# Norm 1's second half inside the q tile loop, a split moved to GpSimd, and a new order of weight chunks

## The chip, the cores and the metric

The kernel runs as one program on the eight NeuronCores of one Trainium2 chip (two dies of four cores), with the same instructions and different data on every core. The metric is device time in microseconds of the slowest core. Three runs of the kernel before gave a median of 1102.26 us (1100.27 to 1104.25).

## The reference, cut to what matters

One layer of a hybrid backbone; context and latent tokens share the weights. Every core has 1280 token columns: 256 "p" (prompt), 512 "s" and 512 "o". The o columns are the other half of a latent request; only their k and v are needed here, not their q. The model dimension of 1024 is kept as eight tiles of 128 partitions, tokens along the free dimension.

```
x += 1/2 * gate1 * SwiGLU_1(RMSNorm(x) * (1 + scale1) + shift1)
u  = RMSNorm(x) * (1 + scale2) + shift2            # "norm 1" in the kernel
P  = u @ w_in                                      # q, k, v, z, conv branch, gates, decay rows
yA = W_a( B * conv3(C * x_a) )
yB = W_dn( RMSNorm_head(o_fwd + o_bwd) * SiLU(z) ) # gated DeltaNet, 8 heads, two directions
x += gate2 * W_o( sigmoid(g_A) * yA + sigmoid(g_B) * yB )
x += 1/2 * gate3 * SwiGLU_2(RMSNorm(x) * (1 + scale3) + shift3)   # "norm 2" ahead of it
```

q, k and v go through a convolution of width 3 along the tokens and a SiLU; q and k are then normalized per head. The decay of each head comes from a softplus of 16 columns of P and a cumulative sum.

## The kernel before, in words

The engines' programs are written out by hand, one block per engine: tensor (PE), scalar (ACT), vector (DVE), gpsimd (POOL) and sync (SP, which only issues DMAs). Each runs in its written order, and semaphores named by what was done (`u_done`, `pa_dve`, ...) tie them together. A wait holds up all that stands behind it on its engine.

The stages in order: norm 0 and first SwiGLU (PE lines L437 and L458), norm 1, the q, k, v stage (L514 for the p and s columns, called "f", L504 for o), eight heads of the DeltaNet, in whose gaps PE does the other projections as "fills" (L625), the tail of output projections (L416, L839, L885), norm 2, second SwiGLU, final norm.

**Norm 1.** For each part of the columns ACT squares eight tiles (L902), PE sums the squares over partitions with a matmul by ones (`norm_sum`, L410), ACT turns the sum into a reciprocal root by a logarithm and an exponential (L908, L910), DVE multiplies x by scale and root (`normed`, L1257), and ACT adds the shift and writes the bf16 tile (`apply`, L915). DVE and ACT alternate through two buffers. The o part is last. All of it is ahead of the q, k, v stage in the order of ACT and DVE; on PE the last two sums of o stand ahead of the first q tile.

**The q, k, v stage.** 24 tiles: 0 to 7 q (f columns only), 8 to 15 k, 16 to 23 v. PE fills a PSUM pair per tile; ACT writes the centre tap of the convolution (`qkv_mid`, L986); DVE adds the left tap (L1382), an edge correction (L1385), the right tap (L1392) and the edge subtraction (L1395); ACT does SiLU (`qkv_silu`, L992) and for q and k the square (`qkv_square`, L1000). ACT's order at step i is mid of tile i, SiLU of tile i-1, mid of the o part of tile i (from tile 8), square of tile i-1. For the q tiles PE may be three tiles ahead (three PSUM pairs).

**Decay rows.** Between the tiles: PE multiplies the 32 row columns (`row_columns`), DVE copies them out, ACT and DVE do sigmoid, softplus, decay; PE makes cumulative sums; behind tile 19 DVE forms the exponents Q4 and splits them into three bf16 parts (L1581 to L1589); PE transposes these (`row_turn`, L568) at steps 21 and 22, and SP spreads them over the stacks for the heads.

**The ring of weight chunks.** Big weights come through four ring slots, in one fixed list of chunks. POOL issues them (`load_to`, L1686); chunk n waits until the user of chunk n-4 has finished. During head h a head's chunk `cxab` (conv branch, first used by the fill "C0" at the head's start), `zg` of the head before (first used after `first_r`) and `ada` (used in merge level 5) are needed. Before, POOL issues all three at the head's start: zg(h-1), ada(10+h), cxab(h+1). In each merge level POOL also resets parts of an identity tile (L1753), which waits for PE's matmuls of that level.

**Norm 2.** PE's last two sums of the p part stand ahead of the first unit of the second SwiGLU (`gu_unit`). ACT does the parts in turn as in norm 1, here s and then p, and then the SiLU of each unit (L947); DVE multiplies by the up half (L1280), which frees the unit's PSUM pair for the third unit behind it.

Of the kernel before, what the change touches and what calls it, by code (L numbers as in the profile page):

```python
# [16 lines left out]
NT = 8  # L17
# [45 lines left out]
def build_nc(final):  # L63
# [31 lines left out]
    with ExitStack() as es:  # L95
# [201 lines left out]
        pos_act, pos_dve = sig("pos_act"), sig("pos_dve")  # L297
        const, stacked = sig("constants_set"), sig("stacks_set")
# [57 lines left out]
        for h in range(H):  # L356
            add_chunk(("cxab", h), w_cxab[h], 4096, (f_mm, (h, "B1")))
            if h > 0:
                add_chunk(("zg", h - 1), w_zg[h - 1], 2048, (f_mm, (h, "G1")))
            add_chunk(("ada", 10 + h), w_ada[10 + h], 4096, (f_mm, (h, "D")))  # L360
# [30 lines left out]
        def _(e):  # L391
# [48 lines left out]
            def down(l, k):  # L440
                segs = SEGS[l]
                last = len(UNITS[l])
                for m in range(8 * len(segs)):
                    seg, j = segs[m // 8], m % 8
                    if l == 0 and j >= 5:
                        q.wait_ge(*loaded(("dn", j)))
                        w = slot(("dn", j))
                    else:
                        q.wait_ge(*ld_dn[j].at(l))
                        w = wdn[l][j]  # L450
                    if m < 6:
                        by, ft = UNITS[l][last - 3 + m // 2]
                        q.wait_ge(*hm.at((l, ft, by)))
                    else:
                        q.wait_ge(*xup.at((k, (m - 6) % 8, segs[(m - 6) // 8])))
                    for ft in range(NFT):
                        q.wait_ge(*hm.at((l, ft, seg)))
                        i = e.matmul(down_bank(m)[:, 0:WIDE[seg]], lhsT=w[:, ft * 128:(ft + 1) * 128], rhs=hTs[l][:, ft, SPAN[seg]],  # L458
                                     start=(ft == 0), stop=(ft == NFT - 1))
                    i.then_inc(*dn_mm.up((l, j, seg)))  # L460
                    sums_beside(k + 1, segs, m)
                norm_sum(k + 1, segs[-1], 6)
                norm_sum(k + 1, segs[-1], 7)
# [92 lines left out]
            def row_turn(n):  # L556

                q.wait_ge(*row_dve.at("lo"))
# [12 lines left out]
            for i in range(24):  # L571
                q.wait_ge(*loaded(("qkv", i // 4)))
                qkv_unit(i, "f")
                if 3 <= i < 19:
                    square_sum(i - 3)
                if i >= 8:
                    qkv_unit(i, "o")
                if i in (1, 5):
                    row_columns(i // 5)
                elif i == 12:  # L580
                    row_sums()
                elif i == 21:
                    row_turn(0)
                    row_turn(1)
                elif i == 22:
                    row_turn(2)
# [301 lines left out]
            norm_sum(2, "p", 6)  # L888
            norm_sum(2, "p", 7)
            for n in range(len(UNITS[1])):  # L890
                gu_unit(1, n)
            down(1, 2)


        @block.scalar
        def _(e):
# [20 lines left out]
            def norm(k, segs):  # L917
# [13 lines left out]
                if k < 3:  # L931
                    for j in range(NT):
                        apply(k, segs[-1], j)
# [44 lines left out]
            norm(1, SEGS[0])  # L978
# [32 lines left out]
            for i in range(25):  # L1011
# [4 lines left out]
                if 8 <= i < 24:  # L1016
                    qkv_mid(i, "o")
                if 1 <= i < 17:
                    qkv_square(i - 1)
                if i == 8:  # L1020
# [6 lines left out]
                elif i == 14:  # L1027
# [191 lines left out]
        def _(e):  # L1219
# [42 lines left out]
            def update_and_norm(k, segs):  # L1262
# [10 lines left out]
                for j in range(NT):  # L1273
# [95 lines left out]
            update_and_norm(0, SEGS[0])  # L1369
# [179 lines left out]
            for i in range(24):  # L1549
# [3 lines left out]
                if i == 6:  # L1553
# [4 lines left out]
                elif i == 9:  # L1558
# [3 lines left out]
                elif i == 13:  # L1562
# [5 lines left out]
                elif i == 19:  # L1568
# [10 lines left out]

                    q.wait_ge(*row_dve.at("py"))  # L1580
                    e.tensor_copy(out=fsv[:, :, :, 0, :], in_=Q4).then_inc(*row_dve.up("hi"))  # L1581
                    q.wait_ge(*row_dve.at("hi"))
                    e.tensor_tensor(out=T1, in0=Q4, in1=fsv[:, :, :, 0, :], op=ALU.subtract).then_inc(*row_dve.up("rest"))
                    q.wait_ge(*row_dve.at("rest"))
                    e.tensor_copy(out=fsv[:, :, :, 1, :], in_=T1).then_inc(*row_dve.up("mid"))
                    q.wait_ge(*row_dve.at("mid"))
                    e.tensor_tensor(out=T1, in0=T1, in1=fsv[:, :, :, 1, :], op=ALU.subtract).then_inc(*row_dve.up("rest2"))
                    q.wait_ge(*row_dve.at("rest2"))
                    e.tensor_copy(out=fsv[:, :, :, 2, :], in_=T1).then_inc(*row_dve.up("lo"))  # L1589
# [84 lines left out]
        def _(e):  # L1674
# [54 lines left out]
            for d in range(2):  # L1729
                e.tensor_copy(out=Mh[:, 8 * d:8 * d + 8, :], in_=over(identb, 8)).then_inc(*aside.up((0, d, 1)))  # L1730
            q.wait_ge(*pa_dve.at((23, "o", "conv")))
            state(0)
            state(1)
            for h in range(H):
                load_to(chunk_of[("cxab", h + 1) if h < 7 else ("zg", 7)] + 1)
# [13 lines left out]
                for lv in range(1, 6):  # L1749
                    for d in range(2):  # L1750
# [211 lines left out]
```

## Time and profile before

| what | value |
|---|---|
| runs, median (range) | 1102.26 us (1100.27 to 1104.25) |
| profiled execution, own time | 1104.57 us |
| its span on the slowest core (core 2) | 1103.0 us |
| spans of the eight cores | 1088.7 to 1103.0 us |
| PE busy | 982.1 us, 89% |
| DVE busy | 583.3 us, 53% |
| ACT busy | 516.7 us, 47% |
| POOL busy | 155.0 us, 14% |

The span runs from the first to the last instruction; the execution's own time is 1.6 us longer. Times in a timeline are microseconds from the span's start. In a timeline row stand start, length, engine, line, operation, output and inputs, how many instructions were merged, and in brackets the idle time ahead with what ended it. A length overlaps the next start a little, since engines are pipelined; so a step is best read from start to start.

### The profile page before, as it was taken

To read this page: it belongs to the slowest core of one execution; us is meant where nothing else is said; L and a number is where in the kernel's file an instruction comes from. 1 tells how busy PE (TensorE), PEld (TensorE's weight loads), DVE (VectorE), ACT (ScalarE), POOL (GpSimd) and SP (SyncE) were. 2 spreads that over 40 slices of the span, in tenths; PEclk is the share of its full clock that TensorE was granted. 3 is DMA by queue.
4 is the path that set the end of the run, shared out by engine and by line. 5 is a ranking of instruction groups with operands and counts; after the bars stand their busy time and mean duration, and the time that the engine had idled before them with its cause. 6 is when DMAs were issued, how large, how long until landed. Compare 5 with 4: busy or idle time off the path is not lost.

```text
span 1103.0 us, 23769 instructions; the slowest of 8 cores (1088.7 to 1103.0 us)
## 1 busy us (share of the span) xinstructions
PE 982.1 (89%) x8677; PEld 602.6 (55%) x8750; DVE 583.3 (53%) x1154; ACT 516.7 (47%) x923; POOL 155.0 (14%) x289
## 2 busy tenths in 40 slices
PE   1399999999999899788898898998987899999997
PEld 0265555554654555456666566566664555566546
DVE  4354221211223878856888878888884555222114
ACT  3263111111334889666777777777772126111112
POOL 1200010000001000024233241332320000100000
PEclk9999999999999999869999999999999999999999
DMA  8992989742114620052360642624509756996003
GB/s 156 173 206 34 166 138 161 124 86 39 73 44 79 100 55 1 3 84 40 71 106 17 105 68 56 108 41 80 93 14 157 148 131 107 163 171 114 1 1 115
DMA packets 29408, 100.03 MB, mean 91 GB/s; under 512 B 5680, under 2 KB 13456, under 8 KB 21616
## 3 DMA queue, kind: packets, MB, share of 16 engines
q0 software_dynamic: 15664, 83.04, 44.4%
q1 hardware_dynamic: 13632, 15.47, 4.4%
q8 instruction: 73, 1.20, 0.5%
q14 instruction: 39, 0.32, 0.1%
HBM read 168.56 MB, written 9.44 MB: 161 GB/s over the span
## 4 chain that ended last, share of the span: by engine, by line
PE 70%; DVE 10%; ACT 8%; issue 7%; DMA 3%; DVEq 0%; ACTq 0%; SPq 0%; POOLq 0%
PE ps L437 28%; PE ps L458 14%; PE ps L625 8%; DVE t_scra L1392 2%; PE ps L416 2%; PE ps L692 2%; PE ps L839 2%; DMA t_ring<-w_gu 2%; PE ps L702 2%; PE ps L410 1%; DVE t_scra L1382 1%; PE ps L514 1%; PE ps L885 1%; PE ps L662 1%; DVE t_xT L1499 1%
## 5 line engine op out<-in xcount | busy, mean ns | idle before, releaser
L437 PE MATMUL ps<-t_uF,t_ring 128*128 128x512 bf16 (+1 forms) x1381 | 232.0, 327 | 6.9 <-DMA t_ring<-w_gu 5.0
L437 PEld LDWEIGHTS ps<-t_uF,t_ring 128*128 128x128 bf16 x1408 | 137.9, 98 | 99.9 <-issue 9.2
L1280 DVE TENSOR_TENSOR t_arena<-t_scrb,ps 128x512 bf16<-128x512 bf16 (+1 forms) x110 | 63.5, 580 | 230.0 <-PE ps L437 216.8
L947 ACT ACTIVATE t_scrb<-ps 128x512 bf16<-128x512 f32 (+1 forms) x110 | 56.0, 511 | 218.9 <-PE ps L437 218.8
L625 PE MATMUL ps<-t_uF,t_ring 128*128 128x384 bf16 x736 | 138.3, 332 | 3.8 <-DVE t_scra L1392 1.6
L458 PE MATMUL ps<-t_arena 128*128 128x512 bf16 (+1 forms) x672 | 119.5, 334 | 0.5
L1248 DVE SCALAR_TENSOR_TENSOR t_xT<-ps,t_modx,t_xT 128x512 f32<-128x512 f32 (+1 forms) x56 | 35.6, 636 | 131.0 <-PE ps L458 120.7
L1114 ACT ACTIVATE t_xT<-ps 128x384 bf16<-128x384 f32 (+2 forms) x264 | 96.8, 479 | 17.0 <-PE ps L710 13.6
L458 PEld LDWEIGHTS ps<-t_arena 128*128 128x128 bf16 x682 | 66.7, 98 | 50.2
L902 ACT ACTIVATE t_uF<-t_xT 128x512 bf16<-128x512 f32 (+1 forms) x64 | 32.2, 519 | 131.7 <-DVE t_xT L1248 122.5
L625 PEld LDWEIGHTS ps<-t_uF,t_ring 128*128 128x128 bf16 x736 | 67.7, 99 | 47.9 <-issue 11.5
L437 PE MATMUL ps<-t_uO,t_ring 128*128 128x512 bf16 x347 | 77.8, 379 | 0.3
L1499 DVE TENSOR_TENSOR t_xT<-ps,t_cb 128x384 bf16<-128x384 f32 x144 | 64.9, 505 | 18.4 <-PE ps L692 17.8
L514 PE MATMUL ps<-t_uF,t_ring 128*128 128x256 bf16 (+1 forms) x378 | 68.9, 337 | 6.4 <-DVE t_scra L1392 5.9
L1753 POOL COPY t_xT<-t_cb 128x192 bf16<-128x192 bf16 (+2 forms) x120 | 39.2, 365 | 188.8 <-PE ps L710 188.8
L514 PEld LDWEIGHTS ps<-t_uF,t_ring 128*128 128x128 bf16 x384 | 37.7, 100 | 37.3 <-issue 12.0
L437 PEld LDWEIGHTS ps<-t_uO,t_ring 128*128 128x128 bf16 x352 | 34.4, 98 | 38.4
L692 PE MATMUL ps<-t_xT 128*128 128x64 bf16 x768 | 36.8, 193 | 17.3 <-ACT t_xT L1114 12.4
L1686 POOL DMA_DIRECT2D t_ring<-w_gu x22 | 11.7, 532 | 280.0 <-PE ps L437 215.0
L1473 DVE TENSOR_TENSOR t_xT<-ps,t_arena 128x512 bf16<-128x512 f32 x56 | 36.4, 685 | 25.1 <-ACT t_arena L1100 25.1
L410 PE MATMUL ps<-t_uF,t_cb 128*128 128x256 bf16 (+1 forms) x63 | 20.5, 351 | 26.8 <-ACT t_uF L902 26.6
L692 PEld LDWEIGHTS ps<-t_xT 128*128 128x128 bf16 x768 | 29.2, 97 | 24.9 <-issue 24.6
(238 smaller groups left out, 1525.8 us busy)
## 6 DMA issues: line engine op xcount, KB each, us to landing
t_ring<-w_gu POOLq DMA_DIRECT2D x22, 1024.0 KB, 13.2
t_ring<-w_ada POOLq DMA_DIRECT2D x18, 1024.0 KB, 14.2
t_arena<-w_down POOLq DMA_DIRECT2D x13, 704.0 KB, 17.0
t_ring<-w_cxab POOLq DMA_DIRECT2D x8, 1024.0 KB, 18.3
t_ring<-w_qkv POOLq DMA_DIRECT2D x6, 1024.0 KB, 9.7
t_ring<-w_zg POOLq DMA_DIRECT2D x8, 512.0 KB, 6.9
x_s<-t_xT SPq DMA_DIRECT2D x8, 384.0 KB, 2.3
t_xT<-x_s SPq DMA_DIRECT2D x8, 384.0 KB, 14.2
```

What stands on the lines that cost most here:

```text
L437: i = e.matmul(ps[:, m * 512:m * 512 + WIDE[seg]], lhsT=r[:, o:o + 128], rhs=u_of(c, seg), start=(c == 0), stop=(c == 7))
L458: i = e.matmul(down_bank(m)[:, 0:WIDE[seg]], lhsT=w[:, ft * 128:(ft + 1) * 128], rhs=hTs[l][:, ft, SPAN[seg]], start=(ft == 0), stop=(ft = ...
L514: m_ = e.matmul(ps[:, s:s + w], lhsT=r[:, o + c * 128:o + (c + 1) * 128], rhs=uF[:, c, s:s + w], start=(c == 0), stop=(c == 7))
L625: m_ = e.matmul(b[:, 0:384], lhsT=r[:, part * 1024 + c * 128:part * 1024 + (c + 1) * 128], rhs=uF[:, c, cols], start=(c == 0), stop=(c == 7))
L692: i = e.matmul(bank(2 * d + lv % 2)[:, (s % 8) * 64:(s % 8 + 1) * 64], lhsT=Yh[:, s, :], rhs=blocks1(Rm, s, MERGE[lv], dir_of(s)), start=T ...
L947: e.activation(out=scrb[ft % 2][:, SPAN[seg]], in_=gu_pair(l, n)[:, 0:WIDE[seg]], func=AF.Silu).then_inc(*sg.up((l, ft, seg)))
L1114: i = e.activation(out=blocks(dst[:, s0:s1, :], b, 1 - k if turned else k), in_=ps[:, o:o + n * 64].rearrange("p (t n b) -> p t n b", t=n, ...
L1248: e.scalar_tensor_tensor(out=xT[:, j, c], in0=ps[:, 0:WIDE[seg]], scalar=modx[:, 24 + k * 8 + j, w:w + 1], in1=xT[:, j, c], op0=ALU.mult, ...
L1280: e.tensor_tensor(out=hTs[l][:, ft, SPAN[seg]], in0=scrb[ft % 2][:, SPAN[seg]], in1=gu_pair(l, n)[:, 512:512 + WIDE[seg]], op=ALU.mult).th ...
L1473: e.tensor_tensor(out=out, in0=ps, in1=dx, op=ALU.mult).then_inc(*ya_dve.up((h, b, g, a)))
L1499: i = e.tensor_tensor(out=blocks(Mh[:, s0:s1, :], b, k), in0=bank(2 * d + lv % 2)[:, o:o + n * 64].rearrange("p (t n b) -> p t n b", t=n, ...
L1753: i = e.tensor_copy(out=stale(Mh[:, s0:s1, :], MERGE[lv], k), in_=stale(over(identb, s1 - s0), MERGE[lv], k))
```

## The change: what it does

Four edits. (1) Norm 1 of the o part no longer stands ahead of the q, k, v stage: DVE does the product for o tile i behind the taps of q tile i, ACT the scaling of o tile i at step i between SiLU and square, and PE's last two sums of o come behind the first q tile. A new argument, `ahead`, makes `norm` and `update_and_norm` leave out their last loop, over the o tiles. The steps of the decay rows move back by one to three tiles. (2) The split of the decay rows into three bf16 parts goes from DVE to POOL. (3) In the ring's list zg(h-1) now stands ahead of cxab(h); POOL issues only ada at a head's start, and zg and cxab for the next head at merge level 4; in head 7 zg(7) goes out with ada at the start, and the first conv_out chunk at level 4. (4) Norm 2's last two sums come behind the first unit of the second SwiGLU.

```diff
@@ chunks
         for h in range(H):
-            add_chunk(("cxab", h), w_cxab[h], 4096, (f_mm, (h, "B1")))
             if h > 0:
                 add_chunk(("zg", h - 1), w_zg[h - 1], 2048, (f_mm, (h, "G1")))
+            add_chunk(("cxab", h), w_cxab[h], 4096, (f_mm, (h, "B1")))
             add_chunk(("ada", 10 + h), w_ada[10 + h], 4096, (f_mm, (h, "D")))
@@ tensor, down
-                norm_sum(k + 1, segs[-1], 6)
-                norm_sum(k + 1, segs[-1], 7)
+                if l:
+                    norm_sum(k + 1, segs[-1], 6)
+                    norm_sum(k + 1, segs[-1], 7)
@@ tensor, row_turn
-                q.wait_ge(*row_dve.at("lo"))
+                q.wait_ge(*split.at("lo"))
@@ tensor, q k v loop
                 qkv_unit(i, "f")
+                if i == 0:
+                    norm_sum(1, "o", 6)
+                    norm_sum(1, "o", 7)
                 if 3 <= i < 19:
                     square_sum(i - 3)
                 if i >= 8:
                     qkv_unit(i, "o")
-                if i in (1, 5):
-                    row_columns(i // 5)
-                elif i == 12:
+                if i in (1, 8):
+                    row_columns(i // 8)
+                elif i == 13:
                     row_sums()
@@ tensor, second SwiGLU
-            norm_sum(2, "p", 6)
-            norm_sum(2, "p", 7)
             for n in range(len(UNITS[1])):
                 gu_unit(1, n)
+                if n == 0:
+                    norm_sum(2, "p", 6)
+                    norm_sum(2, "p", 7)
@@ scalar
-            norm(1, SEGS[0])
+            norm(1, SEGS[0], True)
...
                     qkv_silu(i - 1)
                 if 8 <= i < 24:
                     qkv_mid(i, "o")
+                elif i < 8:
+                    apply(1, "o", i)
                 if 1 <= i < 17:
                     qkv_square(i - 1)
-                if i == 8:
+                if i == 10:
                     q.wait_ge(*row_dve.at("dt"))
...
-                elif i == 14:
+                elif i == 15:
                     q.wait_ge(*row_dve.at("tg"))
@@ vector
-            update_and_norm(0, SEGS[0])
+            update_and_norm(0, SEGS[0], True)
...
                 qkv_taps(i, "f")
                 if i >= 8:
                     qkv_taps(i, "o")
-                if i == 6:
+                else:
+                    normed(1, "o", i)
+                if i == 9:
                     q.wait_ge(*row_mm.at("rp"))
...
-                elif i == 9:
+                elif i == 11:
                     q.wait_ge(*row_act.at("sp"))
...
-                elif i == 13:
+                elif i == 14:
                     q.wait_ge(*row_mm.at("cum"))
...
-                    q.wait_ge(*row_dve.at("py"))
-                    e.tensor_copy(out=fsv[:, :, :, 0, :], in_=Q4).then_inc(*row_dve.up("hi"))
...
-                    e.tensor_copy(out=fsv[:, :, :, 2, :], in_=T1).then_inc(*row_dve.up("lo"))
@@ gpsimd, behind the identity copies, ahead of the state loads
+            q.wait_ge(*row_dve.at("py"))
+            e.tensor_copy(out=fsv[:, :, :, 0, :], in_=Q4).then_inc(*split.up("hi"))
+            q.wait_ge(*split.at("hi"))
+            e.tensor_tensor(out=T1, in0=Q4, in1=fsv[:, :, :, 0, :], op=ALU.subtract).then_inc(*split.up("rest"))
+            q.wait_ge(*split.at("rest"))
+            e.tensor_copy(out=fsv[:, :, :, 1, :], in_=T1).then_inc(*split.up("mid"))
+            q.wait_ge(*split.at("mid"))
+            e.tensor_tensor(out=T1, in0=T1, in1=fsv[:, :, :, 1, :], op=ALU.subtract).then_inc(*split.up("rest2"))
+            q.wait_ge(*split.at("rest2"))
+            e.tensor_copy(out=fsv[:, :, :, 2, :], in_=T1).then_inc(*split.up("lo"))
             q.wait_ge(*pa_dve.at((23, "o", "conv")))
...
-                load_to(chunk_of[("cxab", h + 1) if h < 7 else ("zg", 7)] + 1)
+                load_to(chunk_of[("ada", 10 + h) if h < 7 else ("zg", 7)] + 1)
...
                 for lv in range(1, 6):
+                    if lv == 4:
+                        load_to(chunk_of[("cxab", h + 1) if h < 7 else ("conv_out", 0)] + 1)
                     for d in range(2):
```

## Rows read from the trace of the kernel before

**Rows 1.** The page, chain that ended last: shares of the span by engine.

```profile
PE 70%; DVE 10%; ACT 8%; issue 7%; DMA 3%; DVEq 0%; ACTq 0%; SPq 0%; POOLq 0%
```

**Rows 2.** Table of stretches: length; PE, PEld, DVE, ACT, POOL busy; PE clock, DMA share, GB/s.

```profile
358.30:381.80 23.50, 19.43 (x167) 12.05 (x168) 18.55 (x33) 19.20 (x24) 1.58 (x3) 0.93 0.54 90
```

**Rows 3.** Timeline of ACT, 340 to 400 us.

```profile
348.90 0.89 ACT L915 ACTIVATE t_uF<-t_scra,t_mod 128x256 bf16<-128x256 f32 x2
349.69 0.67 ACT L908 ACTIVATE t_rstd<-ps,t_mx 128x512 f32<-128x512 f32 x1
350.45 0.63 ACT L910 ACTIVATE t_rstd<-t_rstd 128x512 f32<-128x512 f32 x1
352.03 1.38 ACT L915 ACTIVATE t_uO<-t_scra,t_mod 128x512 bf16<-128x512 f32 x2 [0.95 <-DVE t_scra L1257]
...
358.33 1.67 ACT L986 ACTIVATE t_scra<-ps,t_PT 128x768 f32<-128x768 f32 x2
...
364.17 0.84 ACT L1000 ACTIVATE t_arena<-t_arena 128x768 bf16<-128x768 bf16 x1
364.92 0.88 ACT L986 ACTIVATE t_scra<-ps,t_PT 128x768 f32<-128x768 f32 x1
...
381.83 0.90 ACT L986 ACTIVATE t_scra<-ps,t_PT 128x768 f32<-128x768 f32 x1 [0.49 <-PE ps L514]
```

**Rows 4.** Timeline of DVE, 335 to 400 us.

```profile
351.19 1.42 DVE L1257 SCALAR_TENSOR_TENSOR t_scra<-t_xT,t_modx,t_rstd 128x512 f32<-128x512 f32 x2 [2.13 <-ACT t_rstd L910]
...
359.32 1.02 DVE L1382 SCALAR_TENSOR_TENSOR t_scra<-ps,t_PT,t_scra 128x767 f32<-128x767 f32 x1 [1.71 <-ACT t_scra L986]
...
361.77 1.01 DVE L1382 SCALAR_TENSOR_TENSOR t_scra<-ps,t_PT,t_scra 128x767 f32<-128x767 f32 x1
```

**Rows 5.** Timeline of PE, 335 to 400 us.

```profile
347.25 0.59 PE L410 MATMUL ps<-t_uO,t_cb 128*128 128x512 bf16 x2
...
349.58 5.36 PE L514 MATMUL ps<-t_uF,t_ring 128*128 128x512 bf16 x31
...
361.71 4.43 PE L514 MATMUL ps<-t_uF,t_ring 128*128 128x512 bf16 x16 [2.96 <-DVE t_scra L1392]
```

**Rows 6.** Timelines of DVE, then of PE, 398 to 480 us.

```profile
444.98 0.49 DVE L1581 CAST t_arena<-t_arena 128x640 bf16<-128x640 f32 x1
...
458.16 1.02 DVE L1382 SCALAR_TENSOR_TENSOR t_scra<-ps,t_PT,t_scra 128x767 f32<-128x767 f32 x1
...
448.89 1.27 PE L568 MATMUL ps<-t_cb,t_arena 128*96 128x128 bf16 x10 [3.89 <-DVE t_arena L1589]
450.83 4.69 PE L514 MATMUL ps<-t_uF,t_ring 128*128 128x512 bf16 x16 [0.67 <-DVE t_scra L1392]
```

**Rows 7.** Groups of instructions on POOL, shapes apart; count, busy us, mean ns, idle before.

```profile
L1753 POOL COPY t_xT<-t_cb 128x192 bf16<-128x192 bf16 x40 | 18.3, 458 | 188.8 <-PE ps L710 188.8
L1741 POOL TENSOR_TENSOR t_xT<-t_cb,t_xT 128x512 bf16<-128x512 bf16 x16 | 18.1, 1148 | 22.5 <-DVE t_xT L1473 22.5
```

**Rows 8.** Timelines of POOL, then of PE, end of head 2.

```profile
589.59 0.87 POOL L1753 COPY t_xT<-t_cb 128x192 bf16<-128x192 bf16 x3 [3.70 <-PE ps L710]
...
605.93 1.46 PE L625 MATMUL ps<-t_uF,t_ring 128*128 128x384 bf16 x8
```

**Rows 9.** DMA issues 603 to 608 us: count, KB each, us from issue to landing.

```profile
t_ring<-w_ada POOLq DMA_DIRECT2D x1, 1024.0 KB, 14.1
t_ring<-w_cxab POOLq DMA_DIRECT2D x1, 1024.0 KB, 18.7
```

**Rows 10.** Timeline of PE, 805 to 850 us.

```profile
837.06 4.44 PE L416 MATMUL ps<-t_arena,t_ring 128*128 128x512 bf16 x16 [2.46 <-DMA t_ring<-w_conv_out]
```

**Rows 11.** Timelines of ACT, then of DVE, 893 to 945 us.

```profile
918.01 1.38 ACT L915 ACTIVATE t_uF<-t_scra,t_mod 128x512 bf16<-128x512 f32 x2
...
927.50 1.28 DVE L1280 TENSOR_TENSOR t_arena<-t_scrb,ps 128x512 bf16<-128x512 bf16 x2 [2.68 <-PE ps L437]
930.95 0.69 DVE L1280 TENSOR_TENSOR t_arena<-t_scrb,ps 128x512 bf16<-128x512 bf16 x1 [2.17 <-PE ps L437]
```

More of the change, by code:

```diff
@@ L297, in build_nc @@
         pos_act, pos_dve = sig("pos_act"), sig("pos_dve")
+        split = sig("rows_split")
         const, stacked = sig("constants_set"), sig("stacks_set")
@@ L915, in apply, with norm @@
                 e.activation(out=u_of(j, seg), in_=scr[j % 2][:, c], func=AF.Identity, bias=mod[:, col, w:w + 1]).then_inc(*u_done.up((k, j, seg)))
-            def norm(k, segs):
+            def norm(k, segs, ahead=False):
                 for j in range(NT):
@@ L930, in norm @@
                     rstd_of(k, seg)
-                if k < 3:
+                if k < 3 and not ahead:
                     for j in range(NT):
@@ L1260, in normed, with update_and_norm @@
                     e.scalar_tensor_tensor(out=xT[:, j, c], in0=xT[:, j, c], scalar=PT[:, 96 + j:97 + j], in1=rstd[:, c], op0=ALU.mult, op1=ALU.mult).then_inc(*yt_done.up((j, seg)))
-            def update_and_norm(k, segs):
+            def update_and_norm(k, segs, ahead=False):
                 for m in range(8):
@@ L1272, in update_and_norm @@
                             x_update(k, segs, 8 * n + j + 2)
-                for j in range(NT):
+                for j in range(0 if ahead else NT):
                     normed(k + 1, segs[-1], j)
@@ L1578, in _ @@
                     e.tensor_tensor(out=Q4[:, :, 3, :], in0=LK, in1=GC, op=ALU.subtract).then_inc(*row_dve.up("py"))
-                    q.wait_ge(*row_dve.at("py"))
-                    e.tensor_copy(out=fsv[:, :, :, 0, :], in_=Q4).then_inc(*row_dve.up("hi"))
[L1582 to L1588, printed above, removed]
-                    e.tensor_copy(out=fsv[:, :, :, 2, :], in_=T1).then_inc(*row_dve.up("lo"))
             q.wait_ge(*ld_c[5].at(0))
```

## The prediction

> **What bounds the kernel now.** I read the chain of waits first. Over the whole span it is mostly TensorE (PE) [rows 1], so most of the kernel is matmul after matmul. The change touches the stretches where PE is not the whole chain, so I went to the q, k, v stage in the table of stretches: from 358.3 to 381.8 us, the first eight q tiles, ScalarE (ACT) is busy 19.20 of 23.50 us and VectorE (DVE) 18.55 [rows 2]. All three engines are nearly full there, because they overlap.
>
> The timelines show how. For one q tile ACT does the centre tap ("mid", L986), SiLU (L992) and square (L1000); DVE does four tap instructions that start with L1382. DVE works on tile i while ACT does the SiLU and square of tile i-1. Eight tiles take from the first mid at 358.33 to the ninth at 381.83: 23.50 us, 2.94 a tile [rows 3].
>
> Ahead of that, from 350 to 358 us, ACT and DVE scale the eight "o" tiles of norm 1 in turn [rows 3, 4], while PE is three q tiles ahead and then stops for 2.96 us [rows 5]. The tile behind that stop takes PE 4.43 us instead of 2.77 (16/31 of 5.36 [rows 5]), and the granted clock of the stretch is 0.93 [rows 2]: behind this stop PE ran near the lower of its two levels, 1.2 instead of 2.4 GHz. That is the stall the main edit addresses.
>
> **The main edit: the scalings go into the q loop.** The order of the two queues decides. On ACT: mid(i), SiLU(i-1), scaling(i), square(i-1), mid(i+1). On DVE: taps(i), then the product of scaling i. ACT's scaling(i) waits for DVE's product(i); that stands behind taps(i), which wait for mid(i); and mid(i+1) is queued on ACT behind scaling(i). So a closed round forms: every tile goes through both engines one after the other, and the overlap is gone.
>
> The price of a round, start to start:
> - mid to taps: 358.33 to 359.32, 0.99 [rows 3, 4]
> - taps to the next DVE instruction: 359.32 to 361.77, 2.45 [rows 4]
> - product to ACT's scaling: 351.19 to 352.03, 0.84 [rows 3, 4]
> - scaling to the next ACT instruction: half of 1.38, about 0.65 [rows 3]
> - square to the next mid: 364.17 to 364.92, 0.75 [rows 3]
>
> That is 5.68 us. The first tile has no square: 4.93. SiLU(i-1), and once its table load, run while DVE is on the taps. From the first mid to the ninth: 4.93 + 7 x 5.68 = 44.7 us, against 23.5: **+21.2**.
>
> What comes back is the earlier start. PE no longer waits for the last squares: it goes from the sums at 347.25 [rows 5] straight to q tile 0, whose last chunk needs the last p scaling on ACT (348.90 + 0.89 = 349.79 [rows 3]). After that, one 512 and eight 256 matmuls, some 1.1 us (31 took 5.36 [rows 5]), then the two moved sums, 0.4, and on ACT logarithm and exponential as from 349.69 to 351.08 [rows 3]. The first mid starts at about 352.8, not 358.33: **-5.5**. Net **+15.7**. PE does not bind: a q tile costs it 2.8 us, and even 4.69, as the tile after its long stop took [rows 6], is under 5.68. But it idles in each round and may enter tile 8 at the low clock, and tile 8's "o" half can't start until the last scaling. PE was level with ACT there before as well; I take 0, bounds 0 and 3 us. From tile 8 on the order of ACT and DVE is the old one, and the three are so evenly loaded that nothing is made up. The decay rows' steps move by one to three tiles together with their readers; ACT does the same table loads, so 0. The row matmuls three tiles later free a ring slot later, but the chunk for it comes some eight tiles ahead of use.
>
> **The split on POOL.** On DVE the five instructions run from 444.98 to about 448.5, when the last one (L1589) releases PE's row transposes, which have waited 3.89 us and start at 448.89 [rows 6]. On POOL nothing is queued ahead of them; behind them are state loads that wait for the last taps anyway. POOL took 1148 ns for a two-input operation on 512 elements [rows 7]: 1.44 for 640. Its copies cost between half that rate (0.72) and that of a segmented one, 458 ns for 192 [rows 7] (1.5). Five instructions: 3 x 0.72 + 2 x 1.44 = 5.0 as the low end, 3 x 1.5 and f32 at twice the rate, 10.3, as the high end; with 0.1 between them I take 6, near the low end, since the arrays are plain rows. Then DVE is free 3.5 us sooner, but the transposes come 2.5 us later. PE, cold from the wait, does transposes (1.27) and tile 22 (4.69) [rows 6]: 6.1 + 1.3 + 4.7 = 12.1 us behind the split's start at 444.9; mid, then taps at 458.1, where before they began at 458.16 [rows 6]. Tile 23 comes 0.4 later, as PE is now what it waits for. **+0.4**, bounds -0.6 and +4.3.
> Against this move speaks the Trainium skill, GPSIMD Engine Reference, "Engine selection": elementwise work belongs on VectorE, GpSimd is about twice slower with two inputs. This trace agrees in kind (1148 ns for 512 elements on POOL). By that rule alone, with twice DVE's 3.5 us, the step would cost about 1.5 us.
>
> **Ring order.** The zg and cxab chunks for the next head are issued when POOL has finished level 3's copies. For head 2 that is 589.59 + 0.87 = 590.46, and the next head needs cxab at 605.93: 15.5 us [rows 8], and within half a microsecond of that in the other heads. Landing is bounded by the pair zg, ada issued back to back now: the same 1.5 MB land 0.6 (from the first issue to the second) + 14.1 = 14.7 us after the first issue [rows 9]. It just fits: 0, upper bound some tenths in each of seven heads, 3 us. POOL is idle between the copies of two levels, which hides the two issues of about 0.55 us.
> What it gains is at the end: conv_out's first chunk is issued in head 7 instead of after it. PE waits 2.46 us for it now, and the 16 matmuls behind took 4.44 us [rows 10], as after the stop above, instead of 2.77. **-4.1**; low bound -2.5, if the clock falls anyway.
>
> **Norm 2's last sums** go behind the first gate/up unit. That unit's first half still ends with ACT's last s scaling at 919.4 [rows 11], so the sums run at about 921.5 and ACT's logarithm starts 2.6 us later. DVE's first product moves from 927.50 to 930.1 and PE's fourth unit, which needs it, to 930.75. Before, that unit began when the third ended, about 930.85 [rows 11]. **0**, bounds -0.1 and +1.9, a clock drop in the new wait of 2 us (4.69 against 2.77).
>
> **Sum:** 15.7 + 0.4 + 0 - 4.1 + 0 = +12.0 us. The profiled execution took 1104.57, 2.3 above the median of the runs, so about 1116.6 for a profile like it and 1102.3 + 12.0 = **1114.3** for the median.
>
> **Rivals.**
> - *The scalings overlap after all* (the other side: faster). If ACT's scaling did not hold up mid(i+1), a tile would cost ACT its mid, SiLU, square and scaling, 0.8 + 0.8 + 0.8 + 0.65 = 3.2 us; eight of them from 352.8 end at 378.4, 3.4 us ahead of 381.83; with -4.1 and +0.4 about 1095. It decides where the product of tile i is done before ACT reaches it, that is, if DVE did it ahead of taps(i). The listed order speaks against it. 5%.
> - *Partial overlap*, a round of about 4.3 us (SiLU and square hidden, transfers shorter): +9 in the stage less 5.5 and 4.1: no change, about 1102. 3%.
> - *cxab is late in every head*: if the pair lands as late as cxab does now, 18.7 us after its issue, third in its queue [rows 9], it is about 3.8 us late seven times: +27, 1141. For it: the margin is about 0.8 us. Against: two chunks are ahead of it now, one then. Full size 4%; a few tenths a head, 1116 to 1118, 14%.
> - *The split holds PE up* (f32 on POOL at the high end): 1118 to 1119. 10%.
>
> **How the numbers follow.** The forecast has 64%. All cases but the first two rivals are slower. A measurement of this kernel tells 0.3%, about 3 us, from no change. Faster 5%; same 3%, the partial overlap; slower 92%. For the range: rounds shorter by 0.3 us (-2), the split at its low end and the median of after as far below its profile as now give 1109; the split's high end, the cold entry into tile 8 and late cxab chunks in part give 1122.
>
> **What would show it.** In the profile after: ACT's mids (line of qkv_mid) 5.7 us apart for tiles 0 to 7, each ended by a DVE product and ACT's scaling; PE idle for DVE's taps some 3 us in each round; the first mid about 5.5 us sooner after PE's last down matmul. The transposes wait for POOL. No wait for conv_out; C0 of heads 1 to 7 without a DMA wait. The forecast is wrong if the mids stay 3 us apart, or if PE waits for cxab in the heads.

## The result and the profile after

The kernel got slower: 1138.0 us (median of 5 runs, 1136.5 to 1139.5) against 1103.6 (1100.3 to 1105.2) beside it, a ratio of 1.0312 with an interval of 1.029 to 1.0334. That is +34.4 us where +12.0 was forecast. The sign was right, the size was not: the forecast lay below the whole of what was measured, and its range (1109 to 1122) did not hold it. Some executions of either kernel run several per cent longer, with the cores of one die at a lower granted clock; they are left out of the ratios.

Where it went, in stretches between the same PE instructions (the first weight load of each). A length is the difference of two medians, each over the times of that instruction on the eight cores; the end of a head's solve is taken at L726 of the kernel before:

| stretch | before | after | more |
|---|---|---|---|
| norm 1's last down matmul to q tile 0 | 2.7 | 0.4 | -2.3 |
| q tile 0 to tile 8's "o" half | 32.2 | 47.2 | +15.0 |
| tile 8 to tile 16 | 37.8 | 41.0 | +3.2 |
| tile 16 to the row transposes | 29.3 | 32.1 | +2.8 |
| transposes to C0 of head 0 | 13.7 | 11.9 | -1.8 |
| C0 to the end of head 0's solve | 50.2 | 48.4 | -1.8 |
| heads 1 to 7, solve to solve | 310.2 | 326.3 | **+16.1** |
| tail to the first gate/up unit | 89.5 | 85.4 | -4.1 |
| first to ninth gate/up unit | 22.1 | 26.9 | **+4.8** |

Everything else is equal within 0.4 us. The two bold rows are not in the forecast, and the last two rows hold two edits each, as is shown further down. The profile shown below is that of the slowest core (span 1135.1 us); its shares [rows 1] hardly change:

```profile
PE 70%; DVE 9%; ACT 9%; issue 8%; DMA 2%; POOL 1%; DVEq 0%; ACTq 0%; SPq 0%; POOLq 0%
```

**The q stage** does what the forecast says. The timeline of ACT (answers to [rows 3]; in brackets the idle time ahead and what ended it):

```profile
353.55 0.88 ACT L992 ACTIVATE t_scra<-ps,t_PT 128x768 f32<-128x768 f32 x1
357.84 0.72 ACT L921 ACTIVATE t_uO<-t_scra,t_mod 128x512 bf16<-128x512 f32 x1 [3.40 <-DVE t_scra L1265]
358.46 0.88 ACT L992 ACTIVATE t_scra<-ps,t_PT 128x768 f32<-128x768 f32 x1
...
368.37 0.72 ACT L921 ACTIVATE t_uO<-t_scra,t_mod 128x512 bf16<-128x512 f32 x1 [2.66 <-DVE t_scra L1265]
369.00 0.83 ACT L1006 ACTIVATE t_scrb<-t_arena 128x768 bf16<-128x768 bf16 x1
369.73 0.88 ACT L992 ACTIVATE t_scra<-ps,t_PT 128x768 f32<-128x768 f32 x1
...
398.21 0.88 ACT L992 ACTIVATE t_scra<-ps,t_PT 128x768 f32<-128x768 f32 x1
```

L992 is the mid, L921 the scaling, L1265 DVE's product. ACT stands still 2.66 us in a round, for DVE's product; the ninth mid starts 44.66 us behind the first (forecast 44.7).

**The split** on POOL, its first and last instruction, and PE's transposes behind it (answers to [rows 6]):

```profile
462.12 0.72 POOL L1731 CAST t_arena<-t_arena 128x640 bf16<-128x640 f32 x1 [46.61 <-DVE t_arena L1588]
...
466.91 0.72 POOL L1739 CAST t_arena<-t_arena 128x640 bf16<-128x640 f32 x1
```

```profile
468.10 1.27 PE L570 MATMUL ps<-t_cb,t_arena 128*96 128x128 bf16 x10 [6.00 <-POOL t_arena L1739]
```

It takes 5.5 us (forecast 6), PE waits 6.00 us instead of 3.89.

**The heads** show what was not expected. No fill waits for cxab: its transfer lands 12.0 us after its issue. But PE stops, in the middle of a run of matmuls, for nothing that a semaphore shows ("issue"). PE's timeline in heads 1, 2, 3, 6 and 7:

```profile
566.92 0.85 PE L622 MATMUL ps<-t_scb,t_ring 128*128 128x2 bf16 x28 [2.02 <-issue]
...
611.98 0.79 PE L622 MATMUL ps<-t_scb,t_ring 128*128 128x2 bf16 x26
615.80 0.29 PE L622 MATMUL ps<-t_scb,t_ring 128*128 128x2 bf16 x6 [3.03 <-issue]
616.53 2.73 PE L630 MATMUL ps<-t_uF,t_ring 128*128 128x384 bf16 x8
...
664.58 0.37 PE L755 MATMUL ps<-t_arena,t_xT 128*128 128x128 bf16 x2 [2.39 <-issue]
...
803.16 0.29 PE L715 MATMUL ps<-t_xT 128*128 128x64 bf16 x4 [2.06 <-issue]
...
851.66 0.69 PE L622 MATMUL ps<-t_scb,t_ring 128*128 128x2 bf16 x21 [1.90 <-issue]
```

The D fill (L622) is 32 equal matmuls on one loaded chunk; in head 2 it breaks off after 26 of them for 3 us. The fill behind the stop (L630, eight matmuls) takes 2.73 us instead of 1.46, as PE comes back at the lower of its clock's two levels for a while (granted clock 0.79 from 616 to 624 us). POOL had issued the transfers shortly before, and the DMA queues of the next two stretches (packets, MB, share of the 16 engines) tell what they did to another queue:

```profile
604.92 0.59 POOL L1685 DMA_DIRECT2D t_ring<-w_zg  x1
605.51 0.54 POOL L1685 DMA_DIRECT2D t_ring<-w_cxab  x1
```

From 607.4 to 613.4 us:

```profile
q0 software_dynamic: 215, 1.11, 99.1%
q1 hardware_dynamic: 31, 0.02, 1.3%
```

From 613.4 to 614.6 us:

```profile
q0 software_dynamic: 24, 0.20, 82.7%
q8 instruction: 1, 0.02, 5.0%
q1 hardware_dynamic: 22, 0.01, 4.6%
```

q8 is PE's instruction stream. Over the span it moves 73 packets, 1.20 MB, 16 KB each (a block, from here on), and PE executes 8,750 weight loads with a matmul each (8,677 of these are recorded on this core) and 1,354 waits and the like, 258 a packet. For 6 us no packet of it moves beside the 215 of zg and cxab (q1 holds SP's small transfers); one is moved from 613.5 to 614.5, and 1.3 us later PE runs on.

PE's records can be counted against the packets: take the instructions executed when a packet begins, less 256 for each packet moved until then. In heads 1 to 7 of the kernel before that is 161 to 296. For the packet behind level 4's issue it is 348 to 398 in heads 1 to 7 of the changed kernel, and it never goes beyond. On both of these cores 73 matmuls lack a record. The six cores with every record are exact: there the count is 204 to 355 in the kernel before, and all 31 stops of 0.8 us or more in the heads of the changed kernel begin at one and the same count, 443, taken without the late packet; so do the stops in e1, e5 and e7. On all cores PE goes on 1.2 to 1.8 us after that packet has ended. The kernel before has no such stop. PE ran out of instructions.

**The tail** has no wait for conv_out any more (answer to [rows 10], the first conv_out unit):

```profile
868.28 2.76 PE L417 MATMUL ps<-t_arena,t_ring 128*128 128x512 bf16 x16
```

**Norm 2** (answers to [rows 11]; ACT, DVE, then PE):

```profile
947.91 1.39 ACT L921 ACTIVATE t_uF<-t_scra,t_mod 128x512 bf16<-128x512 f32 x2
...
951.86 0.47 ACT L914 ACTIVATE t_rstd<-ps,t_mx 128x256 f32<-128x256 f32 x1 [2.56 <-PE ps L411]
```

```profile
960.08 1.28 DVE L1288 TENSOR_TENSOR t_arena<-t_scrb,ps 128x512 bf16<-128x512 bf16 x2 [2.69 <-ACT t_scrb L953]
```

```profile
949.44 2.10 PE L438 MATMUL ps<-t_uF,t_ring 128*128 128x512 bf16 x9 [0.29 <-ACT t_uF L921]
951.38 0.38 PE L411 MATMUL ps<-t_uF,t_cb 128*128 128x256 bf16 x2
...
961.03 11.21 PE L438 MATMUL ps<-t_uF,t_ring 128*128 128x256 bf16 x69 [2.36 <-DVE t_arena L1288]
```

ACT's logarithm comes 2.56 us behind its last scaling, as forecast (2.6). But PE reaches the fourth unit 9.4 us behind that scaling (949.30 to 958.67), not 11.5, and waits 2.36 us for DVE's product.

### The profile page after: what moved, and what is told of

The parts are those of the page before. It is cut to its first block, busy times and chain, and to the rows that moved or that the text cites. A ratio compares the mean times of both kernels' runs of the same rounds, so it can differ in the third digit from the quotient of the medians.

```text
span 1135.1 us, 23777 instructions; the slowest of 8 cores (1121.8 to 1135.1 us)
## 1 busy us (share of the span) xinstructions
PE 986.6 (87%) x8677; PEld 604.2 (53%) x8750; DVE 580.3 (51%) x1149; ACT 516.6 (46%) x923; POOL 159.3 (14%) x294
## 4 chain that ended last, share of the span: by engine, by line
PE 70%; DVE 9%; ACT 9%; issue 8%; DMA 2%; POOL 1%; DVEq 0%; ACTq 0%; SPq 0%; POOLq 0%
PE ps L438 26%; PE ps L459 13%; PE ps L630 10%; DVE t_scra L1400 2%; PE ps L516 2%; PE ps L417 2%; DMA t_ring<-w_gu 2%; PE ps L697 2%; PE ps L844 2%; PE ps L707 1%; PE ps L411 1%; PE ps L715 1%; PE ps L890 1%; ACT t_xT L1122 1%; ACT t_scra L992 1%
## 5 line engine op out<-in xcount | busy, mean ns | idle before, releaser
L438 PE MATMUL ps<-t_uF,t_ring 128*128 128x512 bf16 (+1 forms) x1381 | 233.6, 328 | 10.2 <-DMA t_ring<-w_gu 5.0
L438 PEld LDWEIGHTS ps<-t_uF,t_ring 128*128 128x128 bf16 x1408 | 138.5, 99 | 104.0 <-issue 12.8
L630 PE MATMUL ps<-t_uF,t_ring 128*128 128x384 bf16 x736 | 142.5, 339 | 3.6 <-ACT t_arena L1064 1.1
L630 PEld LDWEIGHTS ps<-t_uF,t_ring 128*128 128x128 bf16 x736 | 69.3, 101 | 49.6 <-issue 14.4
L459 PEld LDWEIGHTS ps<-t_arena 128*128 128x128 bf16 x682 | 66.7, 98 | 50.2
L908 ACT ACTIVATE t_uF<-t_xT 128x512 bf16<-128x512 f32 (+1 forms) x64 | 32.2, 519 | 131.7 <-DVE t_xT L1256 122.4
L516 PE MATMUL ps<-t_uF,t_ring 128*128 128x512 bf16 (+1 forms) x378 | 72.6, 347 | 7.1 <-DVE t_scra L1400 5.9
L516 PEld LDWEIGHTS ps<-t_uF,t_ring 128*128 128x128 bf16 x384 | 38.4, 103 | 40.9 <-issue 18.3
L1390 DVE SCALAR_TENSOR_TENSOR t_scra<-ps,t_PT,t_scra 128x767 f32<-128x767 f32 (+1 forms) x40 | 36.2, 906 | 32.0 <-ACT t_scra L992 32.0
## 6 DMA issues: line engine op xcount, KB each, us to landing
t_ring<-w_cxab POOLq DMA_DIRECT2D x8, 1024.0 KB, 11.9
t_xT<-x_s SPq DMA_DIRECT2D x8, 384.0 KB, 12.8
```

The costliest lines, as they stand in the source:

```text
L438: i = e.matmul(ps[:, m * 512:m * 512 + WIDE[seg]], lhsT=r[:, o:o + 128], rhs=u_of(c, seg), start=(c == 0), stop=(c == 7))
L516: m_ = e.matmul(ps[:, s:s + w], lhsT=r[:, o + c * 128:o + (c + 1) * 128], rhs=uF[:, c, s:s + w], start=(c == 0), stop=(c == 7))
L630: m_ = e.matmul(b[:, 0:384], lhsT=r[:, part * 1024 + c * 128:part * 1024 + (c + 1) * 128], rhs=uF[:, c, cols], start=(c == 0), stop=(c == 7))
L1390: e.scalar_tensor_tensor(out=dst[:, 1:n], in0=src[:, 0:n - 1], scalar=w0, in1=dst[:, 1:n], op0=ALU.mult, op1=ALU.add).then_inc(*s_.up((*ke ...
```

## The experiments

Each is compared with the kernel before on the same chip. "More" is the ratio less 1, times the median of before beside it. The losses by heads (solve to solve, difference of the medians of the eight cores, us) stand together here, as several experiments are read by them:

| kernel | MB issued in level 4 | h1 | h2 | h3 | h4 | h5 | h6 | h7 | sum |
|---|---|---|---|---|---|---|---|---|---|
| changed kernel | 1.5 | 2.0 | 3.7 | 4.6 | 2.2 | 1.1 | 0.4 | 2.1 | 16.1 |
| e1, ring edit alone | 1.5 | 2.3 | 2.7 | 4.8 | 1.2 | 0.7 | 1.3 | 2.9 | 16.0 |
| e2, all but the ring edit | 0 | 0.1 | -0.3 | 0.0 | 0.6 | -0.1 | -0.1 | 0.0 | 0.2 |
| e5, half a block more | 1.5 | 1.5 | 1.4 | 0.9 | 2.2 | 2.5 | 3.6 | 0.7 | 12.8 |
| e6, one block more | 1.5 | 2.6 | 3.7 | 3.8 | 2.2 | 0.9 | 0.4 | 2.5 | 16.1 |
| e7, zg at the head's start | 1.0 | 1.7 | 3.0 | 3.2 | 0.7 | 0.2 | -0.1 | 2.4 | 11.2 |
| e11, half of cxab | 0.5 | 0.6 | -0.2 | 0.0 | -0.2 | 0.1 | -0.1 | 2.5 | 2.7 |

Head 7 loads conv_out there in all of them but e2 (1 MB). The sums 16.3 and 11.8 in the expectations of e11 are the same losses as means of the cores.

**e1_ring: the ring edit alone.**

```diff
-            add_chunk(("cxab", h), w_cxab[h], 4096, (f_mm, (h, "B1")))
             if h > 0:
                 add_chunk(("zg", h - 1), w_zg[h - 1], 2048, (f_mm, (h, "G1")))
+            add_chunk(("cxab", h), w_cxab[h], 4096, (f_mm, (h, "B1")))
...
-                load_to(chunk_of[("cxab", h + 1) if h < 7 else ("zg", 7)] + 1)
+                load_to(chunk_of[("ada", 10 + h) if h < 7 else ("zg", 7)] + 1)
+                    if lv == 4:
+                        load_to(chunk_of[("cxab", h + 1) if h < 7 else ("conv_out", 0)] + 1)
```

> The kernel before with the ring order and the issue in merge level 4 alone; scalings, split and norm 2 as before. Theory (PE runs out of instructions): the trace of the changed kernel shows PE stopping 2 to 3 us in most heads with no semaphore behind it, while zg and cxab load; if the ring edit causes that by itself, the heads lose about 16 us here too, and the earlier conv_out gives back some 4: about 1103.6 + 12 = 1115 us, and D's line shows 4 to 7 us of idle time put down to issue. Rival (the heads lose only because the scalings or the split shifted ACT, DVE and POOL against PE): no stops, and only the 4 us of conv_out: about 1099.5.

Ratio 1.0150 (1.0131 to 1.0168), 16.5 us more. The D fill, on the core shown for the changed kernel:

```profile
L617 PE MATMUL ps<-t_scb,t_ring 128*128 128x2 bf16 x256 | 8.0, 163 | 5.2 <-issue 5.2
```

In the kernel before this line has no idle time over 0.3 us on any core. The theory holds and the rival (1099.5) falls. It is more than the 12 forecast for it: the tail and the gate/up units behind it gave back 3.3 us and not 4 (medians of the cores), and the time is that of the slowest core, while the stops differ from core to core.

**e2_noring: all but the ring edit.**

```diff
+            add_chunk(("cxab", h), w_cxab[h], 4096, (f_mm, (h, "B1")))
             if h > 0:
                 add_chunk(("zg", h - 1), w_zg[h - 1], 2048, (f_mm, (h, "G1")))
-            add_chunk(("cxab", h), w_cxab[h], 4096, (f_mm, (h, "B1")))
...
-                    if lv == 4:
-                        load_to(chunk_of[("cxab", h + 1) if h < 7 else ("conv_out", 0)] + 1)
```

> The changed kernel with the ring order and the issue of before; scalings, split and norm 2 changed. Theory: the heads come back (-16), conv_out's stall too (+4): about 1138 - 12 = 1126 us, no idle time over 1 us put down to issue on PE. Rival (the heads' loss comes from the other edits): the stops stay, about 1138 + 4 = 1142.

Ratio 1.0142 (1.0122 to 1.0163), 15.7 us more; the heads are back to their old lengths. The theory's direction holds, its 1126 was too high: within the full change the ring edit costs 34.4 - 15.7 = 18.7 us.

**e3_scal: the q stage's edit alone.**

```diff
                 qkv_taps(i, "f")
                 if i >= 8:
                     qkv_taps(i, "o")
+                else:
+                    normed(1, "o", i)
```

with ACT's scaling, the two sums and the decay row steps as in the change.

> The kernel before with the q stage's edit alone (scalings one by one behind the conv taps, norm 1's last two sums behind the first tile, decay row steps moved). The forecast's term for it is +15.7 us, the round of 5.68 us in each of eight tiles: 1119 us, first to ninth mid 44.7 us. Rival (part of the 16.4 us seen in the profile comes from the other edits, or is given back later): 1110 or less.

Ratio 1.0144 (1.0126 to 1.0163), 15.9 us more: the forecast's term of 15.7, alone.

**e4_ahead: the same, with the product ahead of the taps.**

```diff
+                if i < 8:
+                    normed(1, "o", i)
                 qkv_taps(i, "f")
                 if i >= 8:
                     qkv_taps(i, "o")
-                else:
-                    normed(1, "o", i)
```

> As e3, but DVE does the product of scaling i ahead of taps i instead of behind them; ACT's order is unchanged. If the closed round (ACT's scaling waits for a product that stands behind the taps) is what costs the time, the product is now done before the mid ends, a tile costs ACT its mid, SiLU, square and scaling, some 3.1 to 3.3 us, and first to ninth mid is 25 to 27 us: 3 to 5 us faster than the kernel before, about 1099 to 1101. Rival (the interleaving itself costs, by table switches or by the work added to two nearly full engines): the round stays over 4.5 us and the kernel is slower than before by 5 us or more.

Ratio 1.0009 (0.9999 to 1.0019): no change. The round is gone, mids are 3.1 us apart and the ninth comes 27.4 us behind the first; ACT's timeline has no wait for the product left:

```profile
362.69 0.89 ACT L990 ACTIVATE t_scra<-ps,t_PT 128x768 f32<-128x768 f32 x1
363.71 0.84 ACT L996 ACTIVATE t_arena<-t_scra 128x768 bf16<-128x768 f32 x1
364.46 0.71 ACT L919 ACTIVATE t_uO<-t_scra,t_mod 128x512 bf16<-128x512 f32 x1
365.07 0.83 ACT L1004 ACTIVATE t_arena<-t_arena 128x768 bf16<-128x768 bf16 x1
365.81 0.88 ACT L990 ACTIVATE t_scra<-ps,t_PT 128x768 f32<-128x768 f32 x1
```

So the closed round made the 15.9 us: one statement moved by four lines is worth 15 of them. The 3 to 5 us better than before that were expected did not come: the lead of 1.9 us at tile 8 was gone when the row transposes began. A likely reason, not shown by a run: ACT and DVE are as full as they were, and the scalings they took along are the same work.

**e5_pad128 and e6_pad256: PE's instruction stream moved by half a block and by a whole one.**

```diff
-                for t in range(n):
+                for t in list(range(n)) + [t % 6 for t in range(8 if i < 8 else 0)]:
```

That is e5; in e6 the 8 after the second "range(" is 16.

> The changed kernel with 64 one-column matmuls of the square sums done twice over the first eight q tiles (same operands, same columns; 128 more PE instructions, ahead of all heads, where PE idles 2.7 us a round). Theory (PE waits for the next block of its instruction stream, which queues behind zg and cxab): PE's instruction queue moves 16 KB packets, one for each 256 PE instructions, and a head has about 1,245, so a block's end moves by 35 instructions from head to head; that is why the loss over the kernel before goes by heads (h1 to h7: 2.0, 3.7, 4.6, 2.2, 1.0, 0.4, 2.1 us, median of the cores). Half a block more ahead of the heads shifts this pattern by 3.7 heads: small losses in h1 to h3 (about 1.6, 0.6, 1.5), large ones in h5 to h7 (2.6, 4.0, 3.8); the total stays near 1138. Rival (the stop hangs on what the head computes or on the writes into the weight buffers, whatever the place in PE's instruction stream): the pattern stays, h2 and h3 the largest, h5 and h6 the smallest.

> As e5 with 128 matmuls more, 256 PE instructions, one whole block: the place of the block ends in each head is that of the changed kernel. Theory: its pattern again, h2 and h3 the largest (3.7, 4.6), h5 and h6 the smallest (1.0, 0.4); about 1138 to 1139 us. Rival (the added matmuls themselves shift the heads against the transfers): the same change as in e5, twice as far.

Ratios 1.0331 (1.0314 to 1.0349) and 1.0302 (1.0275 to 1.033): both as slow as the changed kernel. The table tells them apart. With half a block the losses are small in h1 to h3 and large in h5 and h6, the reverse of before; with a whole block the old pattern is back, within 0.9 us in each head. What a head loses hangs on where the end of an instruction block falls in it, and the rival (what the head computes) falls. Two things came out otherwise: h7 lost 0.7 us instead of 3.8, and head 0, which had lost nothing, lost 5.7 (C0 to the end of its solve 54.1 us against 48.4 in the changed kernel). For h7 the other transfer in that head, 1 MB of conv_out, may be why; that was not tried apart.

**e7_zgstart: 1 MB instead of 1.5 in level 4.**

```diff
-                load_to(chunk_of[("ada", 10 + h) if h < 7 else ("zg", 7)] + 1)
+                load_to(chunk_of[("zg", h)] + 1)
```

> The changed kernel with zg issued at the head's start, together with ada, so that only cxab (1.0 of the 1.5 MB) is issued in level 4; the ring order is that of the change. Theory: the block of instructions queues behind two thirds of the bytes; its transfer began 6.4 us behind in the worst head and would begin some 2 us sooner, a stop of 3.2 us shrinks to about 1.2, and the heads lose 5 to 8 us instead of 16: 1127 to 1131 us. Rival (any issue in level 4 stops PE, however long the burst): still about 1138.

1128.3 us, ratio 1.0239 (1.0222 to 1.0257): within the theory's 1127 to 1131, and the rival's 1138 falls. The heads' loss went down less than thought (16.1 to 11.2, not to 5 to 8), so the hit of the time is in part luck.

**e8_norm2: norm 2's two sums alone.**

```diff
-            norm_sum(2, "p", 6)
-            norm_sum(2, "p", 7)
             for n in range(len(UNITS[1])):
                 gu_unit(1, n)
+                if n == 0:
+                    norm_sum(2, "p", 6)
+                    norm_sum(2, "p", 7)
```

> The kernel before with norm 2's last two sums behind the first gate/up unit, and nothing else changed. The forecast's term is 0 (bounds -0.1 and +1.9). In the changed kernel PE waited 2.4 us for DVE's first product ahead of the fourth unit and the stretch from the second to the fourth unit took 2.7 us longer, the next five 0.8 to 1.6. Theory: that belongs to this edit alone and the kernel gets 2 to 4 us slower, about 1105. Rival (it needs the earlier conv_out, which keeps PE at its high clock in the first unit): within 1 us of before.

Ratio 1.0029 (1.0015 to 1.0042), 3.2 us more: the theory. PE's timeline, from the sums on, has the changed kernel's wait to the hundredth:

```profile
919.26 0.38 PE L410 MATMUL ps<-t_uF,t_cb 128*128 128x256 bf16 x2
919.48 7.07 PE L437 MATMUL ps<-t_uF,t_ring 128*128 128x512 bf16 x32
928.91 11.46 PE L437 MATMUL ps<-t_uF,t_ring 128*128 128x256 bf16 x82 [2.36 <-DVE t_arena L1281]
```

**e9_split: the split on POOL alone.**

```diff
-                q.wait_ge(*row_dve.at("lo"))
+                q.wait_ge(*split.at("lo"))
```

and the five instructions moved from DVE's list to POOL's, as in the change.

> The kernel before with the split of the decay rows on POOL alone. The forecast's term is +0.4 (bounds -0.6 and +4.3), with five POOL instructions of some 6 us together and PE's row transposes 2.5 us later. In the changed kernel tile 16 to the transposes grew by 2.75 us, of which the q stage's edit alone shows 0.65, and the transposes to the first fill of head 0 shrank by 1.8 to 2.1. Theory (both ends cancel): transposes 2.1 later, first fill of head 0 within 0.3 of before, the kernel within 1 us of before. Rival (the later transposes hold up tile 23 and head 0): 2 to 4 us slower.

Ratio 0.9997 (0.9982 to 1.0012). The transposes come 2.1 us later behind tile 16 and the first fill of head 0 2.1 us sooner behind the transposes: the theory.

**e10_early: conv_out's first chunk early, without the ring edit.**

```diff
-        for g in range(2):
+        for g in (1, 0):
             add_chunk(("conv_out", g), w_conv_out[g], 4096, (ya_mm, g * 4 + 3))
...
+                if h == 7:
+                    load(chunk_of[("conv_out", 0)])
```

The load stands behind the loop over the merge levels; the issue in the ring's order skips that chunk later.

> The kernel before with the ring order of before in all heads; only conv_out's two chunks change places in the ring, and the one that is read first is issued behind head 7's level 5 (its slot is free since zg of head 6) instead of behind head 7's last fill. Theory: what the ring edit gained in the tail (3.3 us from the tail's start to the first gate/up unit, against the median of before) comes without the stops, since one transfer of 1 MB remains at that place, in one head, behind the D fill: 1 to 3.5 us faster than before, 1099 to 1101. Rival (PE also stops in head 7 then, or the gain hung on the other chunks' order): within 1 us of before.

Ratio 0.9959 (0.9946 to 0.9971): 4.5 us faster than before, and the fastest kernel here. POOL issues the first chunk 6.4 us ahead of the second, and the first conv_out unit runs without a wait on all cores:

```profile
818.36 0.60 POOL L1692 DMA_DIRECT2D t_ring<-w_conv_out  x1
824.74 0.53 POOL L1692 DMA_DIRECT2D t_ring<-w_conv_out  x1 [5.79 <-PE ps L625]
```

**e11_half: only 0.5 MB in level 4, with the ring edit.**

```diff
+                    if i in halves:
+                        e.dma_start(out=ring[s][:, 0:2048], in_=src[:, 0:2048]).then_inc(*w_in_slot[s].up(i, 16))
...
+                second_half(h)
+                load_to(chunk_of[("zg", h)] + 1)
```

"second_half" moves columns 2048 to 4095 of cxab(h), with a semaphore of their own, for which the fills A and B wait.

> The kernel before with the ring order of the change, but cxab's transfer in two halves: level 4 issues only the half with the parts that the next head reads first (0.5 MB), and the other half goes with zg and ada at the head's start. Theory: the block of instructions queues behind 0.5 MB instead of 1.5 (heads lose 16.3 us in the kernel with the ring edit alone) or 1.0 (11.8 with zg at the head's start); the heads lose 0 to 6 us, the tail gains 3: 1099 to 1106 us, against 1119 of the ring edit alone. Rival (the stop comes with any transfer at that place): 10 us or more slower than before.

Ratio 0.9998 (0.9985 to 1.0011): the 16.5 us of e1 are gone. Heads 1 to 6 lose 0.2 us together; head 7, which issues 1 MB, loses 2.5 and so the tail's gain. 1.5, 1.0 and 0.5 MB give 16.1, 11.2 and 2.7 us, and without head 7, which loads 1 MB in all three, 14.0, 8.8 and 0.2: the loss goes with what stands ahead of the instruction block.

**e12_both: e10 with e4's q stage.**

```diff
+                if i < 8:
+                    normed(1, "o", i)
                 qkv_taps(i, "f")
...
+                if h == 7:
+                    load(chunk_of[("conv_out", 0)])
```

> e10 (conv_out's first chunk early, ring order of before) with the q stage of e4 (scalings one by one, DVE's product ahead of the taps). e4 won 1.9 us up to tile 8 in the median of the cores and had given it back when the row transposes began. Theory (the two edits add up, and e4's is worth -0.1 to +2 us): within 0.3% of e10, 1098 to 1102. Rival (the earlier start of the q stage is worth something once the tail's stall is gone): 1095 to 1097.

Ratio 0.9974 (0.9959 to 0.9988), 2.9 us faster than before: e10 and e4 added up, and nothing gained over e10.

## Why the prediction was right in part and wrong in size

- **The main edit, +15.7:** right. e3 measured 15.9 (13.9 to 18.0), the round is 5.64 us (5.68 forecast), the first mid comes 5.3 us sooner behind the last down matmul (5.5 forecast), and e4, with the product ahead of the taps, has neither the round nor the loss.
- **The split, +0.4:** right; e9 measured -0.3 (-2.0 to +1.3). POOL's two kinds of instruction took 0.72 and 1.39 us, the low end; all five took 5.5 us, 1.6 times the 3.5 on DVE.
- **Ring order, "0, upper bound some tenths in each of seven heads, 3 us":** this step failed; e1 measured 16.5 with the tail's gain in it. It asked one question, whether cxab lands in time, and answered it rightly: the transfer took 12.0 us, no fill waited. It did not ask what else moves on the same 16 DMA engines. Before, the three chunks are issued at a head's start, where PE works through wide fills, 11 to 26 of its instructions in a microsecond (counted from 606 to 616 us, beside C0 of head 3 [rows 8]), and a late block harms nothing. Level 4 has merges of 64 columns and the D fill, 17 to 61 in a microsecond from 607 to 613 us of the changed kernel. The rival "cxab is late in every head" had the place and much of the size (+27), but not the mechanism.
- **conv_out, -4.1:** right in size by e10, -4.5 (-6.0 to -3.2). The row of -4.1 in the table is no proof of it, since norm 2's edit is in that row and the next: the ring edit alone (e1) changes the two by -2.0 and -1.3, norm 2's alone (e8) by -2.4 and +3.2. And the forecast read its price on a core at the long end. Before, that wait is 0.3 to 2.5 us on the eight cores, and four of them do the 16 matmuls behind it in 2.76 us, not 4.44. It came out since the time is that of the slowest core: over its runs e10 takes 2.0 us off the mean of the cores.
- **Norm 2, 0, at most +1.9:** too small; e8 measured 3.2 (1.7 to 4.6). Log, product and their distance came out as worked out. The baseline was off: "that unit began when the third ended, about 930.85" came from a core whose PE had waited for the last sums and did the first unit at a granted clock of 0.64; without that wait the stretch has 1.00, and PE is at the fourth unit 2.1 us sooner while the product is not. So a step that fitted on that core became a wait. Which core was read decided it: in the kernel before the first unit takes 5.0 us on five cores and 3.3 on three, and e8 has the wait on all eight. What lowers the clock on the five is not settled, as e1 keeps the wait for the sums and has 3.3 on six cores; nor is it shown where all of the 3.2 arises, since e8's two rows come to +0.8. The two rows, length and engines' busy time, then clock, DMA share and GB/s, of before and after:

```profile
918.80:923.50 4.70, 4.65 (x14) 1.79 (x15) 2.52 (x6) 3.36 (x8) 0.00 (x0) 0.64 0.95 157
```

```profile
946.40:951.40 5.00, 3.74 (x16) 1.46 (x17) 2.08 (x4) 2.84 (x6) 1.06 (x2) 1.00 1.00 205
```

Added up: 15.9 + 16.5 + 3.2 - 0.3 = 35.3, against 34.4 for the whole change. One sum among the rivals was off without changing a verdict: a round of 4.3 us makes +10 in the stage (3.55 + 7 x 4.3 against 23.5), not +9.

## What to carry to other kernels

A transfer that lands in time can still cost: look at what PE does while it runs, and where PE issues many small matmuls, keep bursts short or put them beside wide ones. Idle time put down to "issue" in the middle of a uniform run of matmuls, with the instruction queue silent beside a full weight queue, is how it shows; the kernel before already had 0.3 us of it in the D fill of two cores, and that was the hint (on the one of the two with every record, PE stood at the same count of 443). And a row used as a baseline carries the clock of its core: before a step is fitted against it, look at the same step on the other cores, and see whether the edit takes away a wait ahead of it.

## What the hardware showed that was not expected

PE's instruction stream shares the DMA engines with the weights, in blocks of 16 KB, and waits when they are busy: with 1.5 MB ahead of it a block came so late that PE stopped 2 to 3 us in most heads, with 0.5 MB hardly. The Trainium skill (Runtime: NRT & Kernel Launch, "Instruction fetch mechanics") says that an engine's sequencer fetches its program over a DMA queue of its own in blocks of 256 instructions, at a cost that is mostly hidden, with room for 2,048 on PE. The size of the blocks agrees with this trace (258 instructions a packet). The cost does not: PE stood still whenever it had executed 443 instructions more than 256 for each block moved until then, and as that count is 204 to 355 when a block begins to move in the kernel before, PE had some 90 to 240 instructions in hand there (an estimate from these counts), far less than that room would hold. Here the measurement decides.

The Trainium skill (DMA: Bandwidth & Descriptors, "Queues, rings and completion order") also says that each DMA engine takes turns between its queues only after a whole packet of some 9 to 17 descriptors. The 215 weight packets in 6 us without one instruction packet, 13 for each engine, fit that if the profile's packets are counted as descriptors; they are no proof, as the trace does not show when the block was asked for. Where in the DMA engines the block waits is not in the trace; that it waits, and that the wait grows with the bytes, is what e5 to e7 and e11 show.
